# Splitting a bit search between two engines and moving router work: an attention and mixture-of-experts block on one core

## The chip, the core and the metric

The program runs on one core of a Trainium2 chip. The core has five engines, each with its own instruction queue: TensorE (PE in the profile; PEld is its weight load), VectorE (DVE), ScalarE (ACT), GpSimd (POOL) and SyncE (SP, which here issues DMAs only). They are held together by semaphores. SBUF tensors are called "arena" in the rows, PSUM is "ps". The metric is device time in microseconds (us) of one execution, lower is better.

## The reference, cut to what matters

One layer on x of 1024 tokens by 1024 columns, in float32. `positions` is 0 to 1023 in order, so a query may see the keys of its own chunk of 64 and of earlier ones ("causal"; the kernel has a branch for it).

```python
hn = rmsnorm(h, norm_mix_g)
glu_val, glu_gate, q, k, v, qi, ki, wi = split(hn @ w_in)
u = glu_val * sigmoid(glu_gate)                     # 512 channels
u = silu(layernorm(depthwise_conv_31_taps(u)))
# q, k, qi, ki get rotary phases
s_idx = sum_heads(relu(qi @ ki.T) * wi)             # score of each query and key
sel = top_k(where(admitted, s_idx, -inf), 256)      # 256 keys of each query
a = softmax(q @ k[sel].T * 64**-0.5) @ v[sel]       # 8 heads
h = h + concat([u, a]) @ w_out
xn = rmsnorm(h, norm_ffn_g)
top_vals, top_idx = top_k(xn @ w_router + b_router, 4)   # of 32 experts
gates = softmax(top_vals)
# each expert: gu = xb @ w_gate_up + b; clamped swiglu; @ w_down + b; times gate
h = h + sum over a token's 4 experts
return rmsnorm(h, norm_final_g)
```

## The kernel before

Tokens lie in NT = 8 tiles of 128 rows. Nothing is scheduled by a planner: each engine's program is a function that issues its instructions in the order written, and what stands behind a `wait_ge` on a semaphore waits with it. `link(...)` on VectorE is a step that the next one waits for. Where the branch is causal, tile t of the scores is only 128(t+1) keys wide.

**Scores and bit search.** TensorE makes the index scores (L1494 with ScalarE's relu, L1313), VectorE sums them over the heads (L1755). Then `middle` on VectorE looks for the 256th largest score of each query, as a float's bits, from the top bit down. There are 32 rounds. In each, `tally` counts for every tile with more than 256 keys (tiles 2 to 7 in the causal branch) how many scores reach the bound that is tried:

```python
for b in range(30, -1, -1):
    tally(bound_try.bitcast(F32), ALU.is_ge)                                               # L1769, six tiles
    link(V.tensor_scalar(keep, count, TOPK - 0.5, float(1 << b), ALU.is_ge, ALU.mult))     # L1783
    link(V.tensor_tensor(bound, bound, keep, ALU.bitwise_xor))                             # L1784
    if b:
        link(V.tensor_scalar(bound_try, bound, 1 << (b - 1), None, ALU.bitwise_xor))       # L1786
```

Behind the search VectorE makes the masks of the eight tiles (L1808 to L1827), then steps of the convolution.

**Convolution.** 512 channels are four groups. Group 0 is made by ScalarE, which multiplies by one tap at a time (`products`, 31 of them, L1324 and L1329), and GpSimd, which adds (L1630). Groups 1 to 3 are VectorE's, 31 steps each, so 93 steps (L1799, L1802, 1024 columns each). `CONV_AHEAD` says where they stand: in the causal branch 28 before the rows' maxima (L1836), 4 in each of the attention bands 0 to 3, 13 in band 4 and in band 5 all that are left, 36.

**The other engines during the search.** TensorE makes the eight sums of the GLU. ScalarE copies each out of PSUM as a sigmoid and a copy (L1338, L1339), with `PRODUCTS_AFTER` = 0, 0, 4, 4, 4, 4, 4, 4 products behind them, and TensorE then goes on with q, k and v (L1438), which need the same PSUM banks and buffers. GpSimd rotates q and k (L284). The first logits of a head are L1522, each of which needs a PSUM bank that VectorE's maximum (L1836) has read.

**Attention bands.** Eight bands of softmax and products follow. In band 6 VectorE subtracts the channels' means, for which TensorE sums the convolution's output (L1583) once it is complete. The denominators of a band reach VectorE by a copy (L1388), and L1871 and L1875 are the last operations of VectorE in a band.

**Output projection, router, routing.** For each tile TensorE makes 16 products with `w_out` (L783: eight for attention, eight for the convolution), VectorE adds x, which was loaded again (L975, h(t)), takes the root of its mean square from ScalarE and scales and gains the row (L987, hn2(t)). Two tiles behind, TensorE turns hn2 (`turn_hn2`, L759) and multiplies it with the router's weights (L768). `route` (L956 on) takes the four experts. SP loads the parameters of this stage (`moe_sync`, L541 to L544) once the convolution's output is written (`s_uo`), then x again (L546); VectorE's first step of the stage waits for all of them (L966). Experts are then ordered by their count, TensorE makes the experts' biases (L803, L805: 48 products) and the ranks (L814), and rows are gathered by the slots' numbers.

**Experts.** 32 experts of up to 192 rows follow, then rounds for rows beyond a width (none with these inputs). In each, TensorE makes gate and up products (L853) in eight columns j and down products (L861); VectorE makes a swiglu step per column, and between columns 0 and 1 the picks of the next expert (L950), which TensorE's L821 waits for. After the last expert VectorE plans the further rounds (`plan_extras`), each engine runs a loop of 31 possible rounds that does nothing here, and the result is loaded again (L593 of SP), normed and stored.

## Time and profile before

| | |
|---|---|
| time, three runs | 2522.92, 2515.25 and 2521.20 us, median 2521.2 |
| the profiled execution | time 2520.77 us, span 2519.0 us |
| TensorE (PE) busy | 2335.4 us, 93% of the span |
| TensorE weight loads (PEld) | 1933.8 us, 77% |
| VectorE (DVE) | 1279.8 us, 51% |
| GpSimd (POOL) | 607.7 us, 24% |
| ScalarE (ACT) | 446.9 us, 18% |
| DMA | 511.26 MB in all, mean 203 GB/s |
| mean granted TensorE clock | 0.961 of full speed |

All rows come from that one execution, and a sum of them stands against its 2520.77 us. Busy time is what an engine's instructions took, with waiting for a semaphore left out; in timelines the number in brackets is the idle time ahead of an instruction, and behind the arrow stands what ended it.

### The profile page before, as it was taken

The numbers are of one execution on the slowest core, as the hardware profiler recorded it, in microseconds if no ns is written. First come the engines' busy times: TensorE is split into PE (matmuls) and PEld (weight loads), VectorE is DVE, ScalarE is ACT, GpSimd is POOL, SyncE is SP. The second block draws the span as 40 slices with busy tenths as digits, with TensorE's granted clock in tenths as the row PEclk, the third lists the DMA queues.
The fourth block names the chain that finished last, engine by engine and source line by source line (L and its number), as shares of the span: only waits on it lengthen the run. The fifth ranks groups of instructions, "written<-read, shape, count | busy, mean of one in ns | idle before, by whom it ended". The sixth has DMA issues, their size and how long they took to land.

```text
span 2519.0 us, 38087 instructions
## 1 busy us (share of the span) xinstructions
PE 2335.4 (93%) x15358; PEld 1933.8 (77%) x15358; DVE 1279.8 (51%) x2924; ACT 446.9 (18%) x968; POOL 607.7 (24%) x567
## 2 busy tenths in 40 slices
PE   7899999689599879999999999999999999999990
PEld 5434444345245569999999999999999999999990
DVE  5499999869653444334334334334334333343335
ACT  4252311113131111111111111111111111111111
POOL 0004536300000022323323213223323232242210
PEclk9899999799799879999999999999999999999995
DMA  6110100010023199899888888888888798787823
GB/s 176 35 34 0 67 0 1 5 68 1 0 62 118 53 375 323 312 324 327 301 309 317 303 296 312 302 300 307 275 302 313 261 317 292 247 313 256 284 89 142
DMA packets 226472, 511.26 MB, mean 203 GB/s; under 512 B 33296, under 2 KB 33680, under 8 KB 226256
## 3 DMA queue, kind: packets, MB, share of 16 engines
q1 hardware_dynamic: 204544, 449.31, 51.4%
q0 software_dynamic: 21744, 59.40, 6.6%
q8 instruction: 127, 2.08, 0.3%
q14 instruction: 57, 0.47, 0.1%
HBM read 474.72 MB, written 33.95 MB: 202 GB/s over the span
## 4 chain that ended last, share of the span: by engine, by line
PE 76%; DVE 20%; issue 2%; ACT 1%; DMA 1%; SPq 0%; DVEq 0%; ACTq 0%
PE ps L853 41%; PE ps L861 20%; DVE arena L1769 7%; PE ps L783 3%; DVE arena L1802 3%; PE ps L1438 3%; PE ps L1570 2%; DVE arena L1755 2%; PE ps L1522 2%; PE ps L1560 1%; PE ps L821 1%; PE ps L1583 1%; DVE arena L1783 1%; PE ps L768 1%; DVE arena L1786 1%
## 5 line engine op out<-in xcount | busy, mean ns | idle before, releaser
L853 PE MATMUL ps<-arena 128*128 128x128 f32 (+8 forms) x8192 | 1030.7, 287 | 7.0 <-issue 7.0
L853 PEld LDWEIGHTS ps<-arena 128*128 128x128 f32 x8192 | 1014.2, 191 | 11.9 <-issue 7.1
L861 PE MATMUL ps<-arena 128*128 128x128 f32 (+8 forms) x4096 | 508.9, 286 | 0.0
L861 PEld LDWEIGHTS ps<-arena 128*128 128x128 f32 x4096 | 505.9, 191 | 0.0
L1087 DVE TENSOR_SCALAR arena<-ps,arena 128x128 f32<-128x128 f32 (+8 forms) x256 | 93.9, 367 | 573.2 <-PE ps L853 573.2
L630 POOL DMA_INDIRECT h_scratch<-arena x151 | 162.1, 1074 | 853.0 <-DVE arena L1078 816.7
L612 POOL DMA_INDIRECT arena<-xn_scratch,arena x151 | 143.8, 952 | 503.5 <-DVE arena L928 429.7
L701 ACT ACTIVATE arena<-arena 128x128 f32<-128x128 f32 (+8 forms) x256 | 82.5, 322 | 962.9 <-DVE arena L1087 962.9
L1438 PE MATMUL ps<-arena 128*128 128x512 f32 (+1 forms) x640 | 237.6, 529 | 1.2 <-ACT arena L1339 1.2
L1071 DVE STREAM_TRANSPOSE arena<-arena 128x320 f32<-128x320 f32 (+2 forms) x128 | 62.6, 490 | 333.9 <-ACT arena L710 333.5
L1438 PEld LDWEIGHTS ps<-arena 128*128 128x128 f32 x640 | 109.9, 190 | 114.4 <-issue 112.4
L622 POOL DMA_INDIRECT arena<-h_scratch,arena x151 | 145.4, 963 | 194.9 <-DMA h_scratch<-arena 158.3
L1769 DVE TENSOR_SCALAR_CACHE_REDUCE arena<-arena 128x384 bf16<-128x384 f32 (+2 forms) x192 | 169.0, 943 | 1.1
L710 ACT ACTIVATE arena<-ps,arena 128x128 f32<-128x128 f32 (+8 forms) x256 | 93.7, 379 | 398.9 <-PE ps L861 398.9
L1802 DVE SCALAR_TENSOR_TENSOR arena<-arena 128x1024 f32<-128x1024 f32 x90 | 115.2, 1353 | 0.2
L1494 PE MATMUL ps<-arena 128*128 128x512 f32 x256 | 111.7, 599 | 3.7 <-ACT arena L1313 3.7
L783 PE MATMUL ps<-arena 128*128 128x512 f32 x256 | 111.7, 594 | 1.8 <-DVE arena L1893 1.8
L1494 PEld LDWEIGHTS ps<-arena 128*128 128x128 f32 x256 | 49.2, 193 | 66.1 <-issue 66.1
L1093 DVE TENSOR_TENSOR arena<-arena 128x128 f32<-128x128 f32 (+8 forms) x256 | 79.0, 309 | 30.0 <-ACT arena L701 0.9
L783 PEld LDWEIGHTS ps<-arena 128*128 128x128 f32 x256 | 48.0, 190 | 60.0 <-issue 57.4
L1060 DVE STREAM_TRANSPOSE arena<-arena 128x256 f32<-128x256 f32 x151 | 82.8, 608 | 17.4 <-DMA arena<-xn_scratch,arena 17.3
L1089 DVE TENSOR_SCALAR arena<-ps,arena 128x128 f32<-128x128 f32 (+8 forms) x256 | 91.6, 358 | 0.0
(266 smaller groups left out, 1688.8 us busy)
## 6 DMA issues: line engine op xcount, KB each, us to landing
arena<-in_w_gate_up SPq DMA_DIRECT2D x128, 2048.0 KB, 14.4
arena<-in_w_down SPq DMA_DIRECT2D x32, 4096.0 KB, 15.6
arena<-in_w_in SPq DMA_DIRECT2D x6, 2048.0 KB, 8.2
arena<-in_x SPq DMA_DIRECT2D x16, 512.0 KB, 6.6
xn_scratch<-arena SPq DMA_DIRECT2D x9, 512.0 KB, 2.6
h_scratch<-arena SPq DMA_DIRECT2D x9, 512.0 KB, 3.6
arena<-in_w_out SPq DMA_DIRECT2D x1, 4096.0 KB, 14.0
arena<-h_scratch SPq DMA_DIRECT2D x8, 512.0 KB, 7.2
```

The lines of the kernel that those rows point to most:

```text
L612: nc.gpsimd.indirect_dma_start(xg[:, i, :], None, x_quarters, bass.IndirectOffsetOnAxis(slot_idx[it.slot][:, i:i + 1], 0)).then_inc(s_gat, 16)
L622: nc.gpsimd.indirect_dma_start(h_rows[:, i, :], None, h_quarters, bass.IndirectOffsetOnAxis(slot_idx[it.slot][:, i:i + 1], 0)).then_inc(s_ ...
L630: nc.gpsimd.indirect_dma_start(h_quarters, bass.IndirectOffsetOnAxis(slot_idx[it.slot][:, i:i + 1], 0), h_rows[:, i, :], None).then_inc(s_ ...
L710: nc.scalar.activation(yT[:, f % 4, 0:it.width], ps[:, 3 + f % 4, 0:it.width], ACT.Identity, bias=biasdT[:, f, place]).then_inc(s_yT, 1)
L783: last = nc.tensor.matmul(wo_banks(t)[:, n, :], mix(k, t), wout[:, k, 512 * n:512 * n + 512], start=(k == CC), stop=(k == CC - 1))
L853: last = nc.tensor.matmul(ps[:, j % 3, a * CAP:a * CAP + w], w_gu[j // 4][:, k, a, c:c + P], xgT[:, k, 0:w], start=(k == 0), stop=(k == KD ...
L861: return nc.tensor.matmul(ps[:, 3 + f % 4, 0:w], w_dn[it.down][:, k, P * f:P * f + P], hT[:, k, 0:w], start=(k == 0), stop=(k == FJ - 1))
L1087: V.tensor_scalar(gmin[:, 0:w], ps[:, j % 3, 0:w], biasT[:, j, place], LIMIT, ALU.add, ALU.min).then_inc(s_glm, 1)
L1438: last = nc.tensor.matmul(ps[:, u % 2, 0:n], hnT[:, k, t * P:t * P + P], w[:, k, 0:n], start=(k == 0), stop=(k == KD - 1))
L1494: last = nc.tensor.matmul(ps[:, bank, :], w[:, k, m * P:m * P + P], hnT[:, k, 512 * n:512 * n + 512], start=(k == 0), stop=(k == KD - 1))
L1769: V.tensor_scalar((ranks.bitcast(BF16), selg)[t % 2][:, 0:w], score[:, t, 0:w], bits[:, t:t + 1], None, op, ALU.add, accum_out=count[:, t: ...
L1802: V.scalar_tensor_tensor(dst, src[:, k:k + SEQ], w[:, k:k + 1], dst, ALU.mult, ALU.add).then_inc(s_conv, 1)
```

## The change

It has these parts.

1. **Bit search.** ScalarE counts the two widest tiles (6 and 7) with a pass of Sign whose results are accumulated (`sum_signs`); VectorE counts tiles 2 to 5. The count of a sign pass is compared with another constant (`need`). The three small steps become one comparison of two tensors, one shift with xor, and one xor with a column of `bits`, a small table that is loaded at the start. ScalarE waits for the bound of each round (`s_try`), VectorE for ScalarE's sums (`s_signs`). The GLU copies stand ahead of rounds 4, 8, 11, 15, 19, 22, 26 and 29, and one product behind each round from 9 on. After the last round some steps and two more tallies settle the two tiles' bounds.
2. **Convolution.** 60 steps ahead of the maxima and not 28, 4 in each of bands 0 to 3, 9 in band 4, the rest (8) in band 5.
3. **Router.** TensorE turns h and not hn2, between the attention half and the convolution half of the next tile's mix products, and the root comes into the logits in `route`. The router's weights are multiplied by the norm's gain on VectorE, for which they and the gain come in sixteen small loads, in h's order of columns.
4. **Routing.** Experts' places reach `member` by a turning and a product on TensorE; the bias products stand behind the first slot list; the first gate-up weights come in two quarters; the first expert's gates are made inside it.
5. **Further rounds.** `plan_extras` becomes `count_extras` after expert 1 and `place_extras` after expert 2. The puts wait group by group.

```diff
-CONV_AHEAD = {False: (0, 16, 16), True: (28, 4, 13)}
+CONV_AHEAD = {False: (0, 16, 16), True: (60, 4, 9)}
-PRODUCTS_AFTER = [0, 0, 4, 4, 4, 4, 4, 4]
+GLU_AFTER_TALLY = [4, 8, 11, 15, 19, 22, 26, 29]
+FIRST_PRODUCT_TALLY = 9
...
+        def tallied_by_act(causal):
+            return ranked(causal)[-2:] if causal else ranked(causal)[-3:]
...
-        N_PAR, N_BIAS = 7, 2
+        N_PAR, N_BIAS = 22, 2
...
-                for dst, src in ((w_rt, w_router[0].rearrange("(k p) e -> p k e", p=P)),
+                for f in range(4):
+                    for h in range(2):
+                        sp.dma_start(w_rt[32 * f:32 * f + 32].rearrange("p (g h) e -> p g h e", h=2)[:, :, h, :],
+                                     w_router[0].rearrange("(h f g c) e -> f h c g e", h=2, f=4, g=4)[f, h]).then_inc(s_par, 16)
+                        sp.dma_start(gain_cols[32 * f:32 * f + 32].rearrange("p (g h) -> p g h", h=2)[:, :, h],
+                                     norm_ffn_g[0].rearrange("(h f g c) -> f h c g", h=2, f=4, g=4)[f, h]).then_inc(s_par, 16)
...
+                    for n in range(2):
+                        for k in range(CC, KD):
+                            nc.tensor.matmul(wo_banks(t)[:, n, :], mix(k, t), wout[:, k, 512 * n:512 * n + 512],
+                                             start=(k == CC), stop=False)
+                if t >= 1:
+                    turn_h(t - 1)
...
+                if t >= 1:
+                    router(t - 1)
...
-                V.tensor_tensor(logits[:, t, :], ps[:, 6 + t % 2, 0:NE], b_rt, ALU.add).then_inc(s_lgt, 1)
+                V.scalar_tensor_tensor(logits[:, t, :], ps[:, 6 + t % 2, 0:NE], rstd2[:, t:t + 1], b_rt, ALU.mult, ALU.add
+                                       ).then_inc(s_lgt, 1)
...
-            plan_extras()
+                if it.n == 1:
+                    count_extras()
+                if it.n == 2:
+                    place_extras()
...
+            def sum_signs(n, causal):
+                act.wait_ge(s_try, n + 1)
+                for a, t in enumerate(tallied_by_act(causal)):
+                    w, done = keys_of(t, causal), n * len(tallied_by_act(causal)) + a
+                    if done >= 2:
+                        act.wait_ge(s_signs, done - 1)
+                    nc.scalar.activation(tally_junk[done % 2][:, 0:w], score[:, t, 0:w], ACT.Sign, scale=-1.0,
+                                         bias=bound.bitcast(F32)[:, t:t + 1], accum_out=count[:, t:t + 1]).then_inc(s_signs, 1)
...
+                for n in range(32):
+                    for i in range(2 * CC):
+                        if GLU_AFTER_TALLY[i] == n:
+                            copy_glu(i)
+                    sum_signs(n, causal)
+                    if n >= FIRST_PRODUCT_TALLY:
+                        next(channels)
...
-                for b in range(30, -1, -1):
...
+                for n in range(32):
+                    bit = 31 - n
+                    dve.wait_ge(s_try, n + 1)
+                    tally([t for t in ranked_tiles if t not in signed_tiles])
+                    dve.wait_ge(s_signs, (n + 1) * len(signed_tiles))
+                    link(V.tensor_tensor(over, count, need, ALU.is_gt))
+                    if n == 0:
+                        link(V.tensor_scalar(bound, over, -1.0, None, ALU.mult))
+                    else:
+                        link(V.scalar_tensor_tensor(bound, over, bit, bound, ALU.logical_shift_left, ALU.bitwise_xor))
+                    if bit:
+                        V.tensor_tensor(bound, bound, bits[:, bit - 1:bit].to_broadcast([P, NT]), ALU.bitwise_xor).then_inc(s_try, 1)
```

How the change moves instructions is seen in the order of three engines (line, operation, output and input, shape). On ScalarE in the causal branch, before, from the second pair of GLU copies (L1338 and L1339) on; L1324 and L1329 are products:

```order
L1338 ACTIVATE arena<-ps 128x512
L1339 ACTIVATE arena<-ps 128x512
L1338 ACTIVATE arena<-ps 128x512
L1339 ACTIVATE arena<-ps 128x512
L1324 ACTIVATE arena<-arena 128x1024
L1329 ACTIVATE arena<-arena 128x1024 x4
```

The same engine now, from the second pair of copies (L1414, L1415) on; L1406 is a sign pass, L1380 and L1385 are products:

```order
L1414 ACTIVATE arena<-ps 128x512
L1415 ACTIVATE arena<-ps 128x512
L1406 ACTIVATE arena<-arena 128x896
L1406 ACTIVATE arena<-arena 128x1024
L1406 ACTIVATE arena<-arena 128x896
L1406 ACTIVATE arena<-arena 128x1024
L1380 ACTIVATE arena<-arena 128x1024
L1385 ACTIVATE arena<-arena 128x1024
L1406 ACTIVATE arena<-arena 128x896
L1406 ACTIVATE arena<-arena 128x1024
L1385 ACTIVATE arena<-arena 128x1024
L1414 ACTIVATE arena<-ps 128x512
```

Copies and products, which stood by themselves, now stand between pairs of sign passes, of which each pair belongs to one round of the search.

On SP, before, the loads between the attention's and the moe's (L541 the parameters, L546 x again):

```order
L1248 DMA arena<-in_w_out 128x8x1024
L541 DMA arena<-in_w_router 128x8x32
L541 DMA arena<-in_consts 128x288
L541 DMA arena<-in_consts 128x128
L541 DMA arena<-in_consts 128x36
L541 DMA arena<-in_b_router 128x32
L543 DMA arena<-in_norm_ffn_g 128x1024
L544 DMA arena<-in_norm_final_g 128x1024
L546 DMA arena<-in_x 128x1024 x3
```

SP now, from the last two pairs of the sixteen small loads on (L573 and L575; six more pairs stand ahead of these):

```order
L573 DMA arena<-in_w_router 32x4x32
L575 DMA arena<-in_norm_ffn_g 32x4x1
L573 DMA arena<-in_w_router 32x4x32
L575 DMA arena<-in_norm_ffn_g 32x4x1
L581 DMA arena<-in_consts 128x288
L581 DMA arena<-in_consts 128x128
L581 DMA arena<-in_consts 128x36
L581 DMA arena<-in_b_router 128x32
L583 DMA arena<-in_norm_ffn_g 128x1024
L584 DMA arena<-in_norm_final_g 128x1024
L586 DMA arena<-in_x 128x1024 x3
```

One load of the router's weights has become sixteen, and x stands behind them.

On TensorE, before, from the last mix products (L783) to the first product of the first expert (L853); L759 turns hn2, L768 is the router, L803 and L805 are the biases, L814 the ranks, L821 and L827 slot lists:

```order
L783 MATMUL ps<-arena 128x512 x16
L759 MATMUL ps<-arena 128x128 x8
L768 MATMUL ps<-arena 128x32 x8
L759 MATMUL ps<-arena 128x128 x8
L768 MATMUL ps<-arena 128x32 x16
L796 MATMUL ps<-arena 128x32 x8
L799 MATMUL ps<-arena 1x32
L803 MATMUL ps<-arena 128x32 x16
L805 MATMUL ps<-arena 128x32 x8
L814 MATMUL ps<-arena 128x32 x44
```

TensorE now, from the attention half of the last tile's mix products (L824) on; L833 is the other half, L802 turns h, L813 is the router, L845 turns `member`, L852 places it, L943 and L945 are the biases, L903 is the first expert:

```order
L824 MATMUL ps<-arena 128x512 x8
L802 MATMUL ps<-arena 128x128 x8
L833 MATMUL ps<-arena 128x512 x8
L813 MATMUL ps<-arena 128x32 x8
L802 MATMUL ps<-arena 128x128 x8
L813 MATMUL ps<-arena 128x32 x8
L842 MATMUL ps<-arena 128x32 x8
L845 MATMUL ps<-arena 32x128 x8
L848 MATMUL ps<-arena 1x32
L852 MATMUL ps<-arena 128x32 x8
L860 MATMUL ps<-arena 128x32 x44
L867 MATMUL ps<-arena 3x160 x8
```

The turning has moved in between the two halves, one router and one turning fewer stand behind the last half, and the biases have left the place between the experts' order and the ranks.

## Rows read from the trace of the kernel before

**Rows 1.** The page: chain by line; group of L1769 (busy, mean | idle)

```profile
PE ps L853 41%; PE ps L861 20%; DVE arena L1769 7%; PE ps L783 3%; DVE arena L1802 3%; PE ps L1438 3%; PE ps L1570 2%; DVE arena L1755 2%; PE ps L1522 2%; PE ps L1560 1%; PE ps L821 1%; PE ps L1583 1%; DVE arena L1783 1%; PE ps L768 1%; DVE arena L1786 1%
...
L1769 DVE TENSOR_SCALAR_CACHE_REDUCE arena<-arena 128x384 bf16<-128x384 f32 (+2 forms) x192 | 169.0, 943 | 1.1
```

**Rows 2.** Busy times of two stretches of the search (engines in this order)

```profile
core 0: us, PE busy (x) PEld busy (x) DVE busy (x) ACT busy (x) POOL busy (x), PEclk, DMA share, GB/s
...
171.07:174.12 3.05, 3.05 (x7) 1.44 (x6) 3.05 (x9) 0.00 (x0) 0.00 (x0) 0.78 0.58 214
...
171.07:383.72 212.65, 211.47 (x504) 94.31 (x503) 208.25 (x479) 51.89 (x65) 92.80 (x62) 1.00 0.07 23
```

**Rows 3.** All instructions of two lines of the search

```profile
L1783 DVE TENSOR_SCALAR arena<-arena x31: 171/293/1560, 182.3 to 383.3; 128x8 int32<-128x8 f32 x31
...
L1784 DVE TENSOR_TENSOR arena<-arena x31: 166/168/1915, 182.5 to 383.5; 128x8 int32<-128x8 int32 x31
```

**Rows 4.** Timeline of ScalarE (start us, us, instruction, idle before and releaser)

```profile
15.56 0.19 ACT L1258 ACTIVATION_READ_ACCUMULATOR arena<-arena 128x1 f32 x1
...
214.39 4.41 ACT L1329 ACTIVATE arena<-arena 128x1024 f32<-128x1024 f32 x4
...
280.96 0.60 ACT L1338 ACTIVATE arena<-ps 128x512 f32<-128x512 f32 x1 [8.15 <-PE ps L1494]
```

**Rows 5.** Timelines of GpSimd and TensorE, 200 to 481

```profile
215.61 8.43 POOL L1630 TENSOR_TENSOR arena<-arena 128x1024 f32<-128x1024 f32 x4 [0.89 <-ACT arena L1329]
...
461.72 1.12 PE L1446 MATMUL ps<-arena 128*128 128x128 f32 x4 [7.07 <-POOL arena L284]
...
480.95 2.19 PE L1522 MATMUL ps<-arena 64*128 64x128 f32 x10 [14.03 <-DVE arena L1836]
```

**Rows 6.** Timelines of VectorE, ScalarE and TensorE, 443 to 675

```profile
443.79 36.90 DVE L1802 SCALAR_TENSOR_TENSOR arena<-arena 128x1024 f32<-128x1024 f32 x25
...
617.46 43.14 DVE L1802 SCALAR_TENSOR_TENSOR arena<-arena 128x1024 f32<-128x1024 f32 x36
...
635.38 1.21 ACT L1388 ACTIVATE arena<-ps 64x512 f32<-64x512 f32 x2
...
665.46 9.73 PE L1583 MATMUL ps<-arena 128*128 128x512 f32 x16 [26.24 <-DVE arena L1875]
```

**Rows 7.** Timelines of TensorE, SP and VectorE, 734 to 750

```profile
734.70 20.87 PE L783 MATMUL ps<-arena 128*128 128x512 f32 x48 [1.81 <-DVE arena L1893]
...
740.99 1.57 SPq L546 DMA_DIRECT2D arena<-in_x  x3
...
748.86 1.22 DVE L975 TENSOR_TENSOR arena<-ps,arena 128x1024 f32<-128x1024 f32 x1 [0.70 <-DMA arena<-in_x]
```

**Rows 8.** Busy times and timelines of VectorE and TensorE, end of the router

```profile
836.17:838.91 2.74, 2.74 (x26) 2.74 (x25) 1.23 (x1) 1.25 (x3) 0.00 (x0) 1.00 0.00 0
...
867.17:869.05 1.88, 0.00 (x0) 0.00 (x0) 1.68 (x9) 0.00 (x0) 0.00 (x0) 0.50 0.00 0
...
858.35 0.18 DVE L956 TENSOR_TENSOR arena<-ps,arena 128x32 f32<-128x32 f32 x1
...
873.20 7.03 PE L803 MATMUL ps<-arena 32*128 32x32 f32 x32
```

**Rows 9.** Timelines of VectorE and TensorE in expert 2

```profile
1004.85 1.49 DVE L950 TENSOR_TENSOR arena<-arena 128x1280 bf16<-128x1280 f32 x1
...
1010.86 0.71 PE L821 MATMUL ps<-arena 128*6 128x160 bf16 x8
```

**Rows 10.** Busy times and timelines of the end

```profile
2459.40:2468.93 9.53, 0.00 (x0) 0.00 (x0) 8.73 (x25) 0.00 (x0) 4.55 (x4) 0.50 0.15 55
...
2468.93:2475.65 6.72, 0.00 (x0) 0.00 (x0) 6.45 (x8) 0.00 (x0) 0.00 (x0) 0.50 0.00 0
...
2463.63 1.59 POOL L630 DMA_INDIRECT h_scratch<-arena  x1 [0.30 <-issue]
...
2491.68 3.80 SPq L593 DMA_DIRECT2D arena<-h_scratch  x8
...
2498.32 0.16 DVE L1176 RECIPROCAL arena<-arena 128x1 f32<-128x1 f32 x1 [22.68 <-ACT arena L742]
```

More of the change, by code:

```diff
@@ L162, in build @@
         wis = col([NT, HEADS])
-        bound, bound_try = col(NT, I32), col(NT, I32)
-        count, keep = col(NT), col(NT, I32)
+        bound = col(NT, I32)
+        count, need, over = col(NT), col(NT), col(NT, I32)
+        sign, low, carry_bit = col(NT, I32), col(NT, I32), col(NT, I32)
         chunk_q = col(NT)
@@ L177, in build @@
         conv_prod = conv_acc[1:]
+        tally_junk = [at(KT + 4096 * b, [SEQ], BF16) for b in range(2)]
         headrow = at(SM + 4096, [HEADS, P], BF16)
@@ L352, in build @@
         hn2 = [at(VV + 4096 * b, [D]) for b in range(2)]
[L353 removed]
+        h2T_sb = [at(VV + 8192 + 4096 * b, [KD, P]) for b in range(2)]
         gain2 = at(VV + 16384, [D])
@@ L462, in build @@
         s_wgu = [sem(f"gate_up_loaded{q}") for q in range(2)]
+        s_w0 = [sem(f"first_gate_up_loaded{q}") for q in range(2)]
         s_wdn = [sem(f"down_loaded{b}") for b in range(2)]
@@ L989, in moe_vector @@
                 ins.then_inc(s_hn2, 1)
-            for t in range(NT - 3, NT):
+            for t in range(NT - 2, NT):
                 route(t)
@@ L1033, in ranks_of, with turn_x @@
                 return placed[:, :, it.place:it.place + 1]
+            def turn_x(it):
+                dve.wait_ge(s_gat, (it.groups_before + it.groups) * 16)
+                if not (isinstance(it.n, int) and it.n == 0):
+                    dve.wait_ge(s_gu, it.n * FJ)
+                for i in range(it.groups):
+                    V.transpose(xgT[:, :, 32 * i:32 * i + 32], xg[:, i, :].rearrange("p (b j) -> p j b", j=KD)
+                                ).then_inc(s_xgT, 1)
             make_picks(items[0], ranks_of(items[0]), s_pick)
@@ L1339, in _, with index_and_gates @@
                 nc.scalar.activation(rot[i % 2], ps[:, i % 2, :], ACT.Copy).then_inc(s_gluc, 1)
-                for _ in range(PRODUCTS_AFTER[i]):
-                    next(first_channels, None)
+            first_products = sum(PRODUCTS_AFTER)
+            def index_and_gates(causal):
+                relus(causal)
+                channels = products()
+                for n in range(32):
[5 more added lines that the diff above has]
+                        next(channels)
+                act.wait_ge(s_signs, 32 * len(tallied_by_act(causal)))
+            either(act, causal_flag, index_and_gates)
+            first_channels = products(first_products)
             act.wait_ge(s_u, 2 * CC)
@@ L1761, in middle, with tally @@
                 tallies = [0]
-                def tally(bits, op):
-                    for t in ranked_tiles:
+                def tally(tiles, at_bits=bound):
+                    bits = at_bits.bitcast(F32)
+                    for t in tiles:
                         w = keys_of(t, causal)
@@ new lines, in middle @@
+                for t in range(NT):
+                    if t not in ranked_tiles:
+                        link(V.memset(need[:, t:t + 1], 0.0))
+                V.memset(bound, 0).then_inc(s_try, 1)
+                for n in range(32):
[10 more added lines that the diff above has]
+                        V.tensor_tensor(bound, bound, bits[:, bit - 1:bit].to_broadcast([P, NT]), ALU.bitwise_xor).then_inc(s_try, 1)
@@ new lines, in middle @@
+                a0, a1 = signed_tiles[0], signed_tiles[-1] + 1
+                above, up, neg, lo = over[:, a0:a1], carry_bit[:, a0:a1], sign[:, a0:a1], low[:, a0:a1]
+                link(V.tensor_scalar(neg, bound[:, a0:a1], 31, None, ALU.arith_shift_right))
+                link(V.tensor_tensor(above, bound[:, a0:a1], neg, ALU.bitwise_xor))
+                link(V.tensor_scalar(lo, above, 0xFFFF, None, ALU.bitwise_and))
+                link(V.tensor_tensor(above, above, lo, ALU.bitwise_xor))
@@ new lines, in middle @@
+                link(V.tensor_scalar(lo, lo, 1.0, None, ALU.add))
+                link(V.tensor_scalar(up, lo, 0x10000, None, ALU.bitwise_and))
+                link(V.tensor_tensor(lo, lo, up, ALU.bitwise_xor))
+                link(V.tensor_tensor(above, above, up, ALU.add))
+                link(V.tensor_tensor(above, above, lo, ALU.bitwise_or))
+                link(V.tensor_tensor(above, above, neg, ALU.bitwise_xor))
+                tally(signed_tiles, over)
+                for t in signed_tiles:
+                    link(V.tensor_scalar(low[:, t:t + 1], count[:, t:t + 1], keys_of(t, causal) - TOPK + 0.5, -1.0, ALU.is_lt, ALU.mult))
```

265 lines of the change are left out of this document (146 added, 119 removed).

## Prediction

> **What bounds the kernel now.** I read the chain that ended last first. It is TensorE's expert products for 61% of the span, but also VectorE's tally line (7%), VectorE's convolution line (3%) and the 2% called issue [rows 1]. So the experts are a floor that this change hardly touches, and what can be won lies ahead of them, between them and at the end. The timeline of each engine then shows which engine is late in each stage.
>
> *Bit search, 171 to 384.* VectorE tallies six tiles in each of 32 rounds. The 212.65 us are 6.65 a round [rows 2], though six tallies take 169.0/32 = 5.3 of it [rows 1], and three small steps at 0.2 make 5.9. The other 0.7 is waiting in the small steps: most take 0.17 us, but some up to 1.9 [rows 3]; in the timeline these lie while GpSimd works. TensorE meanwhile makes the gated sums and the three projections without a pause, and ScalarE is mostly idle.
>
> *First logits.* TensorE had its first six products done at 480.95-14.03 = 466.9 and then stood 14.03 us, since VectorE ended 28 convolution steps only at 480.69 [rows 5, 6]. Ahead of them it had stood 7.07 us behind GpSimd's last rotation [rows 5].
>
> *Bands.* VectorE does 36 steps in one piece, 617.46 to 660.60, and TensorE waits 26.24 us for them [rows 6].
>
> *Router to first expert*, and the *end*, 2459 to 2498, are chains of short steps with TensorE idle or at little use [rows 8, 10].
>
> **The change, part by part.** The sum is made against the profiled execution: span 2519.0, time 2520.8, which is 0.4 under the median of the three runs.
>
> *A, the bit rounds.* VectorE keeps the four narrow tallies, 3.05 us [rows 2]. Three small steps follow, at 0.17 and 0.03 for the gap [rows 3]: 3.65 a round. ScalarE's sign pass does not stand in the trace. The nearest row is its product, also 1024 columns from SBUF with an operand per partition: 1.09 each when four follow one another, and an accumulator read adds 0.19 [rows 4]. Two passes of 896 and 1024 are some 2.4 us, one product 1.1, so 3.5: hidden behind VectorE's 3.65. In the eight rounds with a GLU copy ScalarE needs two reads of PSUM more (about 0.5 each of the 0.60 shown [rows 4], as they overlap), and catches up over the next rounds. What now stands behind ScalarE's wait for the bound is new: GLU copies, for which TensorE waits. The last GLU sum is ready at 280.96 [rows 4] and its copy stands ahead of round 29. With ten memsets first, round 0 starts at 172.1, so TensorE is not delayed as long as a round takes up to (281.0-172.1)/29 = 3.76. Each 0.1 above costs 2.9 us on the projections. From below a round is 3.65 (no delay); from above it keeps today's 0.7 of waits, 4.35, a delay of 17 us. I take 3.8, a delay of 1, because most of today's small steps do not wait [rows 3].
>
> The search then ends near 294. About 5 for the carry steps and the two extra tallies, 60 for the masks and the first three convolution steps (383.7 to 443.8 today), and 57 more steps at 36.90/25 = 1.48, or 84 [rows 2, 6], give 443. That is over 20 before TensorE has its first products, so the 90 us saved on VectorE are worth no more here than what it was late: 14.0. Of the 7.07 behind the rotation I take half, because VectorE will be idle when the last ones run (bounds 0 and 7). A = 14.0 + 3.5 - 1: **16.5 gained**, between 14 + 7 = 21 and 14 - 17 = -3.
>
> *B, steps moved ahead.* Band 5 has 8 steps left (93 less 60, 16 and 9), 9.6 us from 617.5, so it waits for the copied sums, 636.6 [rows 6], and not for steps. The work behind the steps takes 665.46-660.60 = 4.9, so TensorE starts at 641.4: 24.0 earlier. Its first 16 products took 9.73 after the long idle time; 16 of the same size take 20.87/3 = 6.96 [rows 6, 7]. I take half of the 2.8: **25.4 gained** (24 to 26.8).
>
> *C, sixteen small loads in place of one.* SP issues 22 loads and not 7 before x comes again; an issue is 1.57/3 = 0.5 [rows 7]. Queued behind are x, and VectorE's first step, which waits for all of them. The first addition to h moves from 748.86 to 756.3, and h is there at 757.5. The turning of h(0) now stands between the two halves of tile 1, which TensorE reaches two halves after 734.70, at 748.6 [rows 7]. So it stands 8.9 us, and I add B's 2.8 for the start after it: **11.7 lost** (8 to 15).
>
> *D, router on raw rows.* The turning waits no more for the root and the scaling. The last mix product itself ends 2.7 later, since one turning and one router of 2.74 together now stand ahead of it [rows 8]. Behind it, VectorE begins a route at 858.35 today [rows 8]; the last two, 1.88 each, can then follow at once and end at 862.1 and not 869.05. That is 6.9 less 2.7. The 48 bias products (32 in 7.03, so 10.5 [rows 8]) leave the way to the ranks; eight small ones at 7.03/32 = 0.22 or less each, one after the other, are at most 1.8 in their place. They run while rows are gathered, which takes longer than they do; without that cover they would cost the 10.5 again. The expert's weights are ordered earlier by as much, and the first quarter is its own load. 4.2 + 8.8 = **13 gained** (10 to 16), less 1 for the gate list now inside expert 0.
>
> *E, planning inside the experts.* Its two parts take 9.53 and 6.72 [rows 10]. Queued behind them is the next expert's first swiglu and its picks. These are ready at 1006.34, and TensorE wants them at 1010.86 [rows 9]. With 9.53 ahead they are ready at 1015.9, 5.0 late, and with 6.72 2.2 late; I take 0.6 off each for a short idle time that VectorE has ahead of the swiglu, and add 1.5 for the restart: **7.5 lost** (5 to 9).
>
> *F, the end.* The 16.25 of planning goes. SP's loop over 31 absent rounds (2475.65 to 2491.68 [rows 10]) goes off the way too, since SP runs it early. But VectorE's own loop begins only at 2459.4. At SP's 16.0 it is free at 2475.4. The last put is issued by 2465.2 and the way from load to VectorE is 6.6 [rows 10], so data is there about then. VectorE goes on at 2476 and not 2498.3: **22.3 gained** (16 if its loop is longer than SP's, 23 at most).
>
> 16.5 + 25.4 - 11.7 + 13 - 1 - 7.5 + 22.3 = 57, so 2464.
>
> **A rule against it.** The row of the two-tensor step has a median of 168 ns, and 1915 at most; the one-tensor step has 293 and 1560 [rows 3]. So both kinds wait at times, the two-tensor one less often. By the Trainium skill (GPSIMD Engine Reference, Key points), GpSimd shares its SBUF interfaces with VectorE and contends with instructions that have two SBUF inputs as well as with those in a two-port mode. The trace agrees, with the 1915. By that rule the three new steps are all exposed, and the sum would be that of rival 1; by the medians it is mine.
>
> **Rivals.**
> 1. *A GpSimd add falls on every round.* An add takes 8.43/4 = 2.1 [rows 5]. ScalarE's product ends about 3.5 after the bound, VectorE's last small step starts about 3.45 after it: very near. If the add comes first, that step waits some 1.9, and as both count from the same bound it recurs in rounds 9 to 31. Then round 29 starts 20 x 1.9 = 38 later, TensorE's projections with it: 2501. If half the rounds are hit, 2482. For it: the nearness and the 1.9 seen. Against: it needs the add ahead.
> 2. *The gain's loads, four bytes an element, cost SP far more than 0.5.* At three times that for the sixteen, 16 more: 2480. Against: the queue is empty then.
> 3. *Slower than before: the handoff eats the split.* If waits for semaphores between the two engines keep a round at today's 6.65, the last GLU copy comes at 172.1 + 29 x 6.65 = 365, TensorE is 84 later instead of 1, and the time 2547. It decides from a round of about 5.8, where the delay is 58. Against: that needs more than 2 us of handoffs in each round.
> 4. *Nothing of it tells*, because another wait takes each place: under 8 us in all. I see none that fits.
>
> **Chances.** Forecast with its own range 2450 to 2476: 0.77. Rival 1: 0.12, rival 2: 0.06, rival 3: 0.03, rival 4: 0.02. Low end: all terms at their good bound but for what excludes one another; high end: into rivals 1 and 2, 2490. Within 0.3% of before (about what a measurement can tell from no change): 0.02; slower 0.03; faster 0.95.
>
> **What would show it.** The distance between two rounds (3.7 to 3.8; over 5 is rival 1); the last GLU copy near 281; TensorE's wait for the first reduction gone; the first mean product near 624 (17 and 24 earlier than 665); an idle time of about 9 us in tile 1 of the mix; two gaps in experts 2 and 3; no planning at the end, and VectorE's first final step 17 us after its last addition. A TensorE that is late by more than a few us at the projections would make the prediction wrong.

## The result, and the profile after

The changed kernel takes 2498.8 us (median of four runs, 2497.41 to 2499.96) against 2520.6 for the kernel before; the ratio is 0.9916, 95% interval 0.9899 to 0.9933. So it is faster by 21.8 us and not by the 57 forecast, and lies outside the forecast range of 2450 to 2476. It is 2 us from the 2501 of rival 1, which had been given 12%.

The page of the changed kernel, its chain by line, and from its list of groups VectorE's tallies and convolution steps:

```profile
span 2498.1 us, 38227 instructions
...
PE ps L903 40%; PE ps L911 20%; PE ps L1661 3%; PE ps L833 2%; PE ps L1613 2%; PE ps L824 2%; PE ps L1651 1%; PE ps L867 1%; PE ps L1674 1%; PE ps L1645 1%; DVE arena L1247 1%; PE ps L1644 0%; PE ps L813 0%; DVE arena L1991 0%; PE ps L802 0%
...
L1921 DVE SCALAR_TENSOR_TENSOR arena<-arena 128x1024 f32<-128x1024 f32 x90 | 150.7, 1746 | 0.2
...
L1861 DVE TENSOR_SCALAR_CACHE_REDUCE arena<-arena 128x384 bf16<-128x384 f32 (+4 forms) x130 | 98.7, 815 | 1.4 <-DVE arena L1886 0.3
```

The tallies have left the chain, which had 7% of the span there [rows 1]: 169.0 us of them are 98.7 now. But the same 90 convolution steps take 150.7 us and not 115.2, and the time came back elsewhere. Their group in the kernel before:

```profile
L1802 DVE SCALAR_TENSOR_TENSOR arena<-arena 128x1024 f32<-128x1024 f32 x90 | 115.2, 1353 | 0.2
```

TensorE's longest waits (engine and line, what it waited for, sum, times, longest) say where:

```profile
PE ps L1529 <- ACT arena L1415: 24.0, 1, 24.0
...
PE ps L1537 <- POOL arena L293: 12.1, 2, 6.6
PE ps L867 <- DVE arena L1010: 8.8, 3, 4.0
PE ps L802 <- DVE arena L1037: 7.3, 1, 7.3
```

The first is new: the projections (L1529, before L1438) wait 24.0 us for the last GLU copy. The line left out, 16.6 us at L1519, is nearly the same in the kernel before (16.4). (Two line numbers in the description ahead of the prediction are wrong. L1494, now L1585, is the GLU's sums; the index scores are L1477, now L1568. The reciprocal at the end of a band is L1872 and not L1871.) Two rounds of the search on all engines, from the timeline, show why that copy is late:

```profile
229.41 1.99 POOL L1721 TENSOR_TENSOR arena<-arena 128x1024 f32<-128x1024 f32 x1 [3.44 <-ACT arena L1385]
229.49 1.94 DVE L1886 TENSOR_TENSOR arena<-arena 128x8 int32<-128x8 int32 x1
...
231.47 1.04 ACT L1406 ACTIVATE arena<-arena 128x896 bf16<-128x896 f32 x1 [1.17 <-DVE arena L1886]
...
233.64 1.13 ACT L1385 ACTIVATE arena<-arena 128x1024 f32<-128x1024 f32 x1
...
234.52 0.17 DVE L1880 TENSOR_TENSOR arena<-arena 128x8 int32<-128x8 f32 x1
234.72 0.17 DVE L1884 SCALAR_TENSOR_TENSOR arena<-arena 128x8 int32<-128x8 int32 x1
234.85 2.00 POOL L1721 TENSOR_TENSOR arena<-arena 128x1024 f32<-128x1024 f32 x1 [2.20 <-ACT arena L1385]
234.92 1.95 DVE L1886 TENSOR_TENSOR arena<-arena 128x8 int32<-128x8 int32 x1
236.90 1.04 ACT L1406 ACTIVATE arena<-arena 128x896 bf16<-128x896 f32 x1 [2.13 <-DVE arena L1886]
```

Read it as a circle. The bound is ready at 231.43, the end of the first L1886 shown. ScalarE makes its two sign passes and then its product (L1385), which ends at 234.77. GpSimd's add starts at 234.85. VectorE's first two small steps are through, and the third, on eight columns, starts 0.07 behind the add and ends with it, after 1.95 us. Only then has ScalarE its next bound. Both sides count from the same bound, so the meeting recurs: the round takes 5.43 us. A round without a product is seen as well (its length, then the busy times of the five engines, TensorE's granted clock, the DMA share and GB/s):

```profile
171.39:175.05 3.66, 3.66 (x7) 1.44 (x6) 3.53 (x11) 2.26 (x4) 0.00 (x0) 0.77 0.15 55
```

That is 3.66, to be laid beside the 3.65 that the prediction had worked out. All 31 of the third steps together, and the last GLU copy with the projections behind it:

```profile
L1886 DVE TENSOR_TENSOR arena<-arena 128x8 int32<-128x8 int32 x31 | 38.1, 1230 | 1.1
```

```profile
305.32 0.57 ACT L1414 ACTIVATE arena<-ps 128x512 f32<-128x512 f32 x1
```

```profile
306.43 15.58 PE L1529 MATMUL ps<-arena 128*128 128x512 f32 x32 [24.03 <-ACT arena L1415]
...
494.33 1.12 PE L1537 MATMUL ps<-arena 128*128 128x128 f32 x4 [6.61 <-POOL arena L293]
```

At 0.17 each they would be 5.3 us, so 33 us are holding: 18 of the steps take 1.94, those of rounds 13 to 30, and one 1.14 (at 200.65, beside GpSimd's multiplication for a GLU copy). In rounds 9 to 12 ScalarE was still behind (it has no idle time from 207 to 220), and its adds fell beside tallies. The copy stands ahead of round 29, at 305.3 where 280.96 was needed [rows 4]. The second loss of the stage is the rotation: TensorE waits 12.1 us for GpSimd's last two, where it had waited 7.07 for one [rows 5] and 0.7 for the one ahead of it.

**Where the 21 us come from.** The positions of TensorE, and in the last row of VectorE, at the same places of both kernels give the ledger (positive is earlier than before; A to F are the terms of the prediction):

| place | before | after | earlier by | step alone |
|---|---|---|---|---|
| first product of the softmax's rows (L1538, L1629) | 540.76 | 560.58 | -19.8 | A: -19.8 |
| first mean product (L1583, L1674) | 665.46 | 660.35 | +5.1 | B: +24.9 |
| first convolution half of the mix (L783, L833) | 734.70 | 728.66 | +6.0 | B: +0.9 more |
| last mix product ends | 852.57 | 857.80 | -5.2 | C: -8.5, and -2.7 for one turning and router |
| first expert product (L853, L903) | 906.62 | 893.89 | +12.7 | D: 17.9 less 2.7 is +15.2 |
| slot list for expert 2 (L821, L867) | 965.13 | 953.54 | +11.6 | -1.1 in expert 0 |
| slot list for expert 4 | 1056.59 | 1053.57 | +3.0 | E: -8.6 |
| VectorE's first final step (L1176, L1242) | 2498.32 | 2477.18 | +21.1 | F: +18.1 |

Rows of the kernel before that stand in it and were not shown yet:

```profile
540.76 0.79 PE L1538 MATMUL ps<-arena 128*24 128x128 bf16 x8 [2.56 <-DVE arena L1846]
...
852.57 1.04 PE L759 MATMUL ps<-arena 128*128 128x128 f32 x8
...
906.62 12.85 PE L853 MATMUL ps<-arena 128*128 128x136 f32 x96 [7.03 <-issue]
...
1056.59 0.72 PE L821 MATMUL ps<-arena 128*6 128x160 bf16 x8
```

The rows of the changed kernel, of TensorE and then VectorE:

```profile
560.58 0.61 PE L1629 MATMUL ps<-arena 128*24 128x128 bf16 x8 [2.56 <-DVE arena L1965]
...
660.35 8.80 PE L1674 MATMUL ps<-arena 128*128 128x512 f32 x16 [2.35 <-DVE arena L1994]
...
728.66 7.13 PE L833 MATMUL ps<-arena 128*128 128x512 f32 x16 [1.81 <-DVE arena L2012]
...
749.99 1.97 PE L802 MATMUL ps<-arena 128*128 128x128 f32 x8 [7.33 <-DVE arena L1037]
...
893.89 5.33 PE L903 MATMUL ps<-arena 128*128 128x136 f32 x32 [4.29 <-issue]
...
1003.29 1.23 PE L867 MATMUL ps<-arena 128*6 128x160 bf16 x8 [3.96 <-DVE arena L1010]
...
1053.57 0.72 PE L867 MATMUL ps<-arena 128*6 128x160 bf16 x8 [1.58 <-DVE arena L1010]
```

```profile
2477.18 0.16 DVE L1242 RECIPROCAL arena<-arena 128x1 f32<-128x1 f32 x1 [20.71 <-issue]
```

At the end SP now issues its loads at 2461.88 and not 2491.68 [rows 10], and VectorE's own loop of 31 absent rounds, 20.71 us, is what the end waits for.

### The profile page after: what moved, and what is told of

The parts are those of the page before. It is cut to its first block, busy times and chain, and to the rows that moved or that the text cites. A ratio compares the mean times of both kernels' runs of the same rounds, so it can differ in the third digit from the quotient of the medians.

```text
span 2498.1 us, 38227 instructions
## 1 busy us (share of the span) xinstructions
PE 2337.9 (94%) x15364; PEld 1934.4 (77%) x15374; DVE 1254.1 (50%) x2824; ACT 519.6 (21%) x1098; POOL 642.2 (26%) x567
## 4 chain that ended last, share of the span: by engine, by line
PE 74%; DVE 3%; issue 2%; ACT 1%; SPq 0%; DVEq 0%; DMA 0%; ACTq 0%
PE ps L903 40%; PE ps L911 20%; PE ps L1661 3%; PE ps L833 2%; PE ps L1613 2%; PE ps L824 2%; PE ps L1651 1%; PE ps L867 1%; PE ps L1674 1%; PE ps L1645 1%; DVE arena L1247 1%; PE ps L1644 0%; PE ps L813 0%; DVE arena L1991 0%; PE ps L802 0%
## 5 line engine op out<-in xcount | busy, mean ns | idle before, releaser
L903 PE MATMUL ps<-arena 128*128 128x128 f32 (+8 forms) x8192 | 1033.5, 288 | 4.3 <-issue 4.3
L903 PEld LDWEIGHTS ps<-arena 128*128 128x128 f32 x8192 | 1016.6, 191 | 9.5 <-issue 4.4
L911 PEld LDWEIGHTS ps<-arena 128*128 128x128 f32 x4096 | 505.9, 191 | 0.0
L1529 PE MATMUL ps<-arena 128*128 128x512 f32 (+1 forms) x640 | 239.4, 532 | 25.7 <-ACT arena L1415 24.0
L1529 PEld LDWEIGHTS ps<-arena 128*128 128x128 f32 x640 | 110.5, 192 | 140.2 <-issue 112.8
L1921 DVE SCALAR_TENSOR_TENSOR arena<-arena 128x1024 f32<-128x1024 f32 x90 | 150.7, 1746 | 0.2
L1585 PE MATMUL ps<-arena 128*128 128x512 f32 x256 | 112.1, 600 | 5.4 <-ACT arena L1396 3.7
L1585 PEld LDWEIGHTS ps<-arena 128*128 128x128 f32 x256 | 49.1, 192 | 68.4 <-issue 65.6
L1861 DVE TENSOR_SCALAR_CACHE_REDUCE arena<-arena 128x384 bf16<-128x384 f32 (+4 forms) x130 | 98.7, 815 | 1.4 <-DVE arena L1886 0.3
L1721 POOL TENSOR_TENSOR arena<-arena 128x1024 f32<-128x1024 f32 x30 | 59.9, 1996 | 93.0 <-ACT arena L1385 92.9
L1154 DVE SCALAR_TENSOR_TENSOR arena<-arena 128x128 f32<-128x128 f32 (+8 forms) x256 | 79.0, 309 | 8.9
```

Of the source, the lines that this page charges most:

```text
L903: last = nc.tensor.matmul(ps[:, j % 3, a * CAP:a * CAP + w], w_gu[j // 4][:, k, a, c:c + P], xgT[:, k, 0:w], start=(k == 0), stop=(k == KD ...
L911: return nc.tensor.matmul(ps[:, 3 + f % 4, 0:w], w_dn[it.down][:, k, P * f:P * f + P], hT[:, k, 0:w], start=(k == 0), stop=(k == FJ - 1))
L1529: last = nc.tensor.matmul(ps[:, u % 2, 0:n], hnT[:, k, t * P:t * P + P], w[:, k, 0:n], start=(k == 0), stop=(k == KD - 1))
L1585: last = nc.tensor.matmul(ps[:, bank, :], w[:, k, m * P:m * P + P], hnT[:, k, 512 * n:512 * n + 512], start=(k == 0), stop=(k == KD - 1))
L1861: V.tensor_scalar((ranks.bitcast(BF16), selg)[t % 2][:, 0:w], score[:, t, 0:w], bits[:, t:t + 1], None, ALU.is_lt, ALU.add, accum_out=coun ...
L1921: V.scalar_tensor_tensor(dst, src[:, k:k + SEQ], w[:, k:k + 1], dst, ALU.mult, ALU.add).then_inc(s_conv, 1)
```

## The experiments

All times are medians of four runs or more, and each edit is made to the changed kernel, or in experiments 9 to 11 to that of experiment 8. The kernel before took 2517.7 beside the first four runs, 2518.3 beside the next four and 2520.4 beside the last.

**1. The product ahead of the sign passes.** The same work on ScalarE, in another order inside a round:

```diff
-                    sum_signs(n, causal)
                     if n >= FIRST_PRODUCT_TALLY:
+                        act.wait_ge(s_try, n + 1)
                         next(channels)
+                    sum_signs(n, causal)
```

> The changed kernel with one edit: from round 9 on, ScalarE waits for the round's bound and makes its product ahead of its two sign passes, not behind them. Theory (GpSimd's add, which follows the product, covers VectorE's third small step and holds it until the add ends): the add then runs beside VectorE's tallies, from about 1.2 to 3.2 us after the bound, and the small steps come at 3.5 and later, behind the sign passes. A round takes 3.65 + 0.5 = 4.1 to 4.2 and not 5.44, the last GLU copy comes some 20 us earlier, and the time is 2476 to 2482. Rival (an add slows whatever VectorE does while it runs, the tallies too): the round stays over 5, and the time at 2495 to 2500. Rival (handing over between the two engines costs the time): a round stays at 5.4 as well, but with VectorE idle ahead of its first small step and not with a long small step.

Measured: 2478.56 us, ratio to the kernel before 0.9848 (95% interval 0.9831 to 0.9864), as expected, and 20.7 under the run of experiment 2. A round on ScalarE, GpSimd and VectorE (line numbers are one higher behind the edit):

```profile
228.47 1.15 ACT L1385 ACTIVATE arena<-arena 128x1024 f32<-128x1024 f32 x1 [0.70 <-DVE arena L1887]
...
229.69 2.00 POOL L1722 TENSOR_TENSOR arena<-arena 128x1024 f32<-128x1024 f32 x1 [2.01 <-ACT arena L1385]
...
230.47 1.01 DVE L1862 TENSOR_SCALAR_CACHE_REDUCE arena<-arena 128x768 bf16<-128x768 f32 x1
...
231.88 0.17 DVE L1881 TENSOR_TENSOR arena<-arena 128x8 int32<-128x8 f32 x1 [0.39 <-ACT arena L1406]
232.08 0.17 DVE L1885 SCALAR_TENSOR_TENSOR arena<-arena 128x8 int32<-128x8 int32 x1
...
232.28 0.17 DVE L1887 TENSOR_TENSOR arena<-arena 128x8 int32<-128x8 int32 x1
```

The add now runs from 229.69 to 231.69, beside the two widest tallies, which take 0.88 and 1.01 as they do alone; the small steps come behind it, at 0.17. The round is 4.01, TensorE's wait for the last copy 6.9 and not 24.0. The rival that an add slows whatever VectorE does is ruled out by the tally's row. Handing over costs 0.1 (from 231.78, where ScalarE's last sum is read, to 231.88); the rest of the 0.39 is ScalarE's longer round.

**2. A third step on one tensor.**

```diff
-                        V.tensor_tensor(bound, bound, bits[:, bit - 1:bit].to_broadcast([P, NT]), ALU.bitwise_xor).then_inc(s_try, 1)
+                        V.tensor_scalar(bound, bound, 1 << (bit - 1), None, ALU.bitwise_xor).then_inc(s_try, 1)
```

> The changed kernel with one edit: the third small step of a round takes one tensor and a constant, as before the change, and not two tensors. If only a step with two SBUF tensors is held by a GpSimd add, it takes 0.17, a round 3.65, TensorE waits at most a few us for its projections, and the time is 2465 to 2475. If a one-tensor step of this shape is held as well (the kernel before had such steps of 1.5 to 1.9 us), it takes 1.9, rounds stay 5.44 and the time is within 2 us of the changed kernel's. I expect the second.

Measured: 2499.26 us, ratio 0.9931 (0.9914 to 0.9947). The step's group:

```profile
L1886 DVE TENSOR_SCALAR arena<-arena 128x8 int32<-128x8 int32 x31 | 38.3, 1235 | 1.1
```

38.3 us against 38.1: the one-tensor step is held just as long, as expected. So it was not the two operands of the new step that mattered, but, with experiment 1, where in the round it stands. As the edit changes nothing, this run also serves as the changed kernel's time beside the first four.

**3. The products later.**

```diff
-FIRST_PRODUCT_TALLY = 9
+FIRST_PRODUCT_TALLY = 25
...
-                        next(first_channels, None)
+                        for _ in range(3):
+                            next(first_channels, None)
```

> The changed kernel with the products of group 0 moved: seven in rounds 25 to 31 and not 23 in rounds 9 to 31, the others three behind each of the eight copies of v. Theory of the adds: only some seven rounds are held, the rounds up to 24 take 3.66; the last GLU copy comes at about 171.3 + 29 x 3.66 + 4 x 1.8 = 285 (281 at the earliest), not 305, and the time is 2475 to 2485. Handing over: rounds stay over 5 without adds too, and the time within 3 us of the changed kernel's. Against a full gain: the adds end at the projections' v, and GpSimd's rotations start behind them.

Measured: 2490.66 us, ratio 0.9894 (0.9877 to 0.9910), which is above the 2475 to 2485 expected. The first half of the expectation held: the projections start at 283.70. But TensorE then stands at the first logits (its timeline, GpSimd's, and VectorE's):

```profile
283.70 16.89 PE L1530 MATMUL ps<-arena 128*128 128x512 f32 x32 [3.06 <-ACT arena L1415]
...
492.52 2.19 PE L1614 MATMUL ps<-arena 64*128 64x128 f32 x10 [17.33 <-DVE arena L1956]
```

```profile
302.01 52.63 POOL L1722 TENSOR_TENSOR arena<-arena 128x1024 f32<-128x1024 f32 x23 [0.95 <-ACT arena L1385]
```

```profile
395.35 96.91 DVE L1922 SCALAR_TENSOR_TENSOR arena<-arena 128x1024 f32<-128x1024 f32 x57
```

23 adds now stand in one piece beside VectorE's masks, which take 79.7 us (312.62 to 392.31) where the changed kernel had needed 48.3 (332.48 to 380.81). VectorE's convolution steps end at 492.3 (the first three, L1918, stand ahead of the 57 shown), and TensorE waits 17.3 for them. The stall went, and the same adds held other steps.

**4. The convolution steps back where they were.** `CONV_AHEAD` for the causal branch (28, 4, 13) and not (60, 4, 9).

> The changed kernel with the convolution steps where they stood before (28 ahead of the maxima, 4, and 13 with 36 in the last band). Step B of the prediction: VectorE again makes 36 steps in one piece, and TensorE waits some 25 us for them in band 5. In return VectorE ends its first piece 32 x 1.94 = 62 us earlier, at about 437, so GpSimd's last rotations are not slowed by it, which gives up to 10 us back ahead of the first logits. So 2498.8 + 25 - 0 to 10 = 2514 to 2524. Rival (the place of the steps is worth nothing, the gain of B comes from elsewhere): 2495 to 2502.

Measured: 2515.89 us, ratio 0.9993 (0.9984 to 1.0003), so not to be told from the kernel before: 16.6 slower than the run of experiment 2 on the same chip. TensorE's wait in band 5 is back, and the first logits come 8.3 earlier than experiment 2's 499.39:

```profile
491.09 1.19 PE L1613 MATMUL ps<-arena 64*128 64x128 f32 x6 [3.10 <-issue]
...
676.57 9.46 PE L1674 MATMUL ps<-arena 128*128 128x512 f32 x16 [26.24 <-DVE arena L1994]
```

The 16.6 and the 8.3 given back make 24.9. So B is about as large as forecast, and has a price in A that the prediction did not name: while VectorE's steps and GpSimd's rotations run together, each slows the other.

**5. x ahead of the small loads.** SP's order, and VectorE's wait for the small loads behind its first addition:

```diff
                 sp.wait_ge(s_uo, 2 * CC)
+                sp.wait_ge(s_head, 2 * HEADS)
+                for t in range(3):
+                    sp.dma_start(x_again[t], x_t[t]).then_inc(s_xr[t], 16)
                 for f in range(4):
...
-            dve.wait_ge(s_par, 16 * N_PAR)
...
+                if t == 0:
+                    dve.wait_ge(s_par, 16 * N_PAR)
```

> The changed kernel with one edit: SP issues the three loads of x ahead of the 22 small loads, and VectorE's wait for the small loads stands behind the first addition to h. Theory (step C: sixteen more small loads in SP's queue delay x, h(0) and so the turning between the halves of the second tile): h(0) is there at about 740, TensorE's wait of 7.3 us and its slow start behind it go, and the time falls by 7 to 9, to 2490 to 2492. Rival (the wait then falls on the router's first product, which needs the small loads): a gain of 0 to 3.

Measured: 2489.84 us, ratio 0.9888 (0.9871 to 0.9904), 9.5 under the changed kernel on the same chip (experiment 12) and 0.2 under what was expected. The turning of h(0) starts at 741.88, right behind the attention half of the mix, and the wait of 7.3 us is gone.

**6. The planning in single steps,** one behind a swiglu in six columns each of experts 1 to 6:

```diff
+                    if 1 <= it.n <= 6 and j not in (0, 3):
+                        next(planning, None)
...
-                if it.n == 1:
-                    count_extras()
-                if it.n == 2:
-                    place_extras()
```

> The changed kernel with one edit: the planning of further rounds is cut into its single steps, one behind a swiglu in six columns each of experts 1 to 6, where VectorE is idle for 2.2 us each, and not in two pieces behind experts 1 and 2. Theory (step E: the two pieces stand ahead of the next expert's first swiglu and picks, and cost 8.6 us): both waits of TensorE for the picks go, and the time falls by 8 to 9, to 2490. Rival (each step delays a swiglu that TensorE needs): a gain under 3.

Measured: 2489.72 us, ratio 0.9888 (0.9872 to 0.9905), 9.6 under experiment 12. The picks for experts 3 and 4 no longer hold TensorE:

```profile
997.80 0.72 PE L867 MATMUL ps<-arena 128*6 128x160 bf16 x8
1043.53 0.72 PE L867 MATMUL ps<-arena 128*6 128x160 bf16 x8
```

**7. The planning at the end,** as before the change.

> The changed kernel with one edit: both parts of the planning at the end, as before the change. Steps E and F: 8.6 us come back in experts 2 and 3, and 18 us are lost at the end, so 2498.8 + 9.5 = 2507 to 2510. Rival (the end is set by the loop over further rounds alone, which runs anyway): the time falls by 8, to 2490.

Measured: 2507.45 us, ratio 0.9955 (0.9941 to 0.9969). VectorE's first final step comes at 2485.74, SP's loads at 2479.22. Against experiment 6, which has no wait for the picks either, 17.7 us are lost at the end: that is F, 18.1 in the ledger. Experiment 6 itself gives E, 9.6 where the ledger has 8.6.

**8. Experiments 1, 5 and 6 together.**

> The edits of the product ahead of the sign passes, of x ahead of the small loads and of the planning in single steps together. They touch three stages that follow one another, so their gains should add: 20 + 8 + 8.6, a time of 2460 to 2466. If they overlap, more than 2470.

Measured: 2459.5 us, ratio 0.977 (0.9754 to 0.9787), 0.5 under what was expected. The gains add: 20.7, 9.5 and 9.6 are 39.8, and 2459.5 is 39.9 under experiment 12.

**9 to 11. Two more edits on top of 8:** `CONV_AHEAD` (52, 4, 10); the last GLU copy ahead of round 28 (`GLU_AFTER_TALLY` 4, 8, 11, 15, 18, 22, 25, 28); and both.

> The kernel with three edits (product ahead of the sign passes, x ahead of the small loads, planning in single steps) and besides it 52 convolution steps ahead of the maxima and not 60, 10 in band 4 and so 15 in band 5. Theory: VectorE's steps and GpSimd's rotations slow each other while they run together (1.94 for 1.28, and 7.7 for 4.4 a rotation), and GpSimd's last two rotations hold TensorE for 9.8 us; with 8 steps fewer VectorE ends 15 us earlier, the last rotations run alone, and 4 to 6 us come back ahead of the first logits, while band 5 has 9.5 us of idle time for the 7 steps more. 2453 to 2456. Rival (the rotations are held by TensorE's own pace and not by VectorE): no difference to the three edits' 2459.5.

> The kernel with three edits and the last GLU copy ahead of round 28 and not 29 (the fifth and seventh one round earlier too). In the three edits' kernel TensorE still waits 7.5 us for that copy. A round takes 4.0, so it comes 4 us earlier, and the time is 2455 to 2457. Rival (the copy then waits for the sum and holds the round, and TensorE gains nothing): 2459 to 2461.

> Both together, 52 steps and the last copy ahead of round 28. If the gains add, 2449 to 2453.

Measured: 2454.62 us (ratio 0.9741, 0.9725 to 0.9758), 2460.7 (0.9767, 0.9751 to 0.9784) and 2454.06 (0.9742, 0.9725 to 0.9758). The eight steps gave their 4.9 us, as expected. The earlier copy gave nothing, where 2.5 to 4.5 had been expected, and the two edits together stayed above their 2449 to 2453. TensorE's waits without it and with it (experiments 8 and 10):

```profile
PE ps L1560 <- POOL arena L293: 9.8, 2, 6.6
PE ps L1552 <- ACT arena L1437: 7.5, 1, 7.5
```

```profile
PE ps L1560 <- POOL arena L293: 11.9, 2, 6.2
...
PE ps L1552 <- ACT arena L1437: 3.6, 1, 3.6
```

The wait for the copy fell by 3.9, that for GpSimd rose by 2.1, and the end of GpSimd's last rotation moved by 0.3 only (472.01 to 471.71). With the conflict out of the rounds, GpSimd's rotations are what this stage waits for, and TensorE's earlier start is given back in front of them. Experiments 9 and 11 can't be told apart (their intervals are the same); either is 66 us under the kernel before and 45 under the changed one.

**12. The changed kernel again,** as a measure for 9 to 11.

> The changed kernel itself, on the chip of these runs, as the measure for the other three: 2497 to 2500.

Measured: 2499.35 us, ratio 0.9921 (0.9905 to 0.9938).

## Why the prediction was wrong

**The step that failed** is in A: "I take 3.8, a delay of 1, because most of today's small steps do not wait". The rounds without a product are 3.66, as worked out. But those from round 13 on, where GpSimd's adds meet the third step, are 5.43, the last copy is 24.3 late and not 1, and A is -19.8 and not +16.5. The difference of 36.3 is the whole miss of 35 us, as the misses of the other terms nearly cancel. It is made up so: 23.3 from the copy, 3.5 from the projections behind it (TensorE's slower start, and a wait of 1.7), 8.8 from the rotation (3.5 was to be gained, and 5.3 more were lost between the last projection and the first logits), and 0.7 from the maxima. Experiment 1 took the holding away and gave 20.7 back. The upper bound of the term, 4.35 with a loss of 17 us, was too low as well: it kept today's average of 0.7 of waits per round, which is no bound. In the old loop the adds were started by a ScalarE that ran free of the rounds, so they met a small step now and then [rows 3]; in the new one the product, the add and the small step all count from the same bound, and a near meeting comes again in each round. The prediction had these numbers, 3.5 against 3.45, but put them into a rival at 12% and left them out of the sum and its bounds. Nor did the medians it went by tell a kind of step: the old third step, L1786, has one tensor as well, with a median of 172 ns and 1903 at most. The trace has 3.42 (from the bound at 231.43 to the add at 234.85) against 3.49 to the third step.

By the Trainium skill (SBUF — State Buffer, SBUF: two separate sides), VectorE and GpSimd share a pair of ports by an exclusive lock, which whichever instruction starts first keeps to its end, while the other stands. The trace agrees: L1886 starts 0.07 behind the add and ends with it. The section named in the prediction has two kinds of VectorE instruction that are concerned, those with two SBUF inputs and those in a two-port mode. The third step of the changed kernel is of the first kind. The one-tensor step of experiment 2 was held as well (38.3 us); that it ran in a two-port mode is not shown by a trace.

**A, the other terms.** The 14.0 behind VectorE's steps went (13.3 net). The half of 7.07 behind the rotation was not gained: VectorE was not idle when the last rotations ran, as the rounds had ended 28 us later (321.8 and not about 294) and its steps took 1.94 each and not 1.48. The wait grew from 7.8 to 12.1. Moving steps away made it smaller: experiment 4 has 4.15 left, and experiment 9 has 4.1 where experiment 8 had 9.8.

**B** (+25.4 forecast) is +24.9, and 25.9 with the second mean product; experiment 4 shows it from the other side, 24.9.

**C** (-11.7) is -8.5: a wait of 7.3 and a slow turning behind it (1.97 for 1.04). The mechanism was right (experiment 5); SP's issue of its 22 loads took 10.3. The first addition to h, counted from the start of the stage, comes 5.9 later than before (748.71 against 748.86, in a stage that begins 6.0 earlier), where 7.5 had been added.

**D** (+13) is +15.2; it has no experiment of its own. **E** (-7.5) is -8.6 (3.96 and 1.58 of waiting, and slower products behind the first: 6.36 for 3.97), shown by experiment 6. **F** (+22.3) is +18.1: SP's loop does run early, but VectorE's own takes 20.7 and not SP's 16.0; the prediction had named that case and given it 16.

**The rivals.** Rival 1 is what happened, in place and mechanism: "that step waits some 1.9" (1.77 more than its 0.17), "recurs in rounds 9 to 31" (18 rounds), "20 x 1.9 = 38 later" (24.3, since the adds meet the step in rounds 13 to 30, three of them behind the last copy, and the other rounds left TensorE 3 us of slack). That its 2501 lies 2 us from the 2498.8 is in part luck: its delay was 13.7 too long, and the other losses of A, 13.0 in all, were not in it. Rivals 2, 3 and 4 did not occur: SP issued the small loads 0.47 apart, those of the gain too, handing over costs 0.1, and the change told by more than 8 us.

## What to carry to other kernels

Where a loop on one engine and work on another are started by the same event, write their times from that event side by side, down to a tenth of a microsecond, before taking an average of today's waits. A VectorE step on eight columns cost 1.9 us here beside a GpSimd add; order the loop so that the add runs beside instructions that it doesn't hold (here the accumulating tallies). When a stall is removed, ask which engine's chain is next: here GpSimd's rotations, which gave back all of a 4 us gain.

## What the runs showed of the hardware

- An add of GpSimd on 1024 columns (2.00 us) held these of VectorE's instructions: two-tensor and one-tensor steps on eight int32 columns (0.17 to 1.95), and in experiment 3, beside adds in one piece, the masks' scan (3.17 for 1.49 on 640 columns). It didn't hold the accumulating tally from float32 to bfloat16 (0.61, 0.74, 0.88 and 1.01 for 384 to 768 columns, beside an add and alone).
- VectorE's convolution steps and GpSimd's rotations slowed each other while they ran together: a step took 1.94 for 1.28, a rotation 7.7 for 4.2. The rotation's last operation in the changed kernel, and alone in experiment 9:

```profile
L293 POOL TENSOR_TENSOR arena<-arena 128x512 f32<-128x512 f32 x16 | 33.5, 2095 | 1.3
```

```profile
L293 POOL TENSOR_TENSOR arena<-arena 128x512 f32<-128x512 f32 x4 | 5.1, 1265 | 0.3
```

- ScalarE's pass of Sign with a sum takes 1.04 us for 896 columns and 1.13 for 1024, and the reads of the two sums lie mostly under what follows: 2.26 for the pair, where 2.4 had been estimated from the products.
- TensorE came out of its 24 us of idle time slower: 32 products took 15.58 us at a mean granted clock of 0.90, so partly at the lower of its two levels (1.2 and 2.4 GHz), where the 32 products ahead of the idle time (at 268.40) took 14.00 at 1.00. That is 1.6 of A's loss beside the 24.3.
